# VectorE's numbering of extra tiles and of token places, spread over the second to the fifth expert

**Profile.** The page is one execution under the profiler, slowest core; times in us unless marked ns, Lnnn a source line. Parts: engine busy times, 40 slices in busy tenths (PEclk is TensorE's granted clock), DMA queues, the critical chain, the costliest instruction groups (busy, mean ns, idle before and its releaser), DMA issues.

```text
span 809.2 us, 9944 instructions
## 1 busy us (share of the span) xinstructions
PE 778.2 (96%) x3973; PEld 612.7 (76%) x3973; DVE 604.8 (75%) x827; ACT 430.4 (53%) x477; POOL 96.6 (12%) x152
## 2 busy tenths in 40 slices
PE   2999999999999999999999999999999999999994
PEld 2588987889988888888767888777777777777763
DVE  4899999973556484471447468999989899998967
ACT  5644733323286132353454133777887878778742
POOL 6000011010000000000010000117201011000560
PEclk9999999999999999999999989999999999999998
DMA  9604135944974426232030285999999999999982
GB/s 253 216 4 169 63 89 164 137 147 157 320 289 173 170 102 259 99 110 104 1 105 1 105 321 218 340 396 330 327 371 393 404 400 402 400 391 406 376 161 105
DMA packets 44703, 181.68 MB, mean 225 GB/s; under 512 B 8496, under 2 KB 12656, under 8 KB 38192
## 3 DMA queue, kind: packets, MB, share of 16 engines
q1 hardware_dynamic: 36496, 155.46, 53.7%
q0 software_dynamic: 6560, 20.44, 9.1%
q10 hardware_dynamic: 1600, 5.13, 1.6%
HBM read 167.00 MB, written 17.95 MB: 229 GB/s over the span
## 4 chain that ended last, share of the span: by engine, by line
PE 88%; DVE 4%; DMA 4%; ACT 2%; issue 1%; SPq 0%; DVEq 0%
PE bank L1731 84%; PE bank L1734 4%; DMA slot<-in_w_in_dram 2%; DMA slot<-in_glu_w_dram 2%; DVE slot_r L1076 1%; DVE areg L1076 1%; DVE areg_r L1076 1%; ACT slot_r L737 0%; ACT memreg L837 0%; DVE hreg L1076 0%; ACT greg_r L902 0%; ACT slot_r L833 0%; ACT hreg_r L840 0%; SPq L451 0%; DVE slot L1080 0%
## 5 line engine op out<-in xcount | busy, mean ns | idle before, releaser
L1731 PE MATMUL bank<-slot_r 128*128 128x512 f32 (+1 forms) x672 | 206.6, 372 | 0.2 <-DVE slot_r L1076 0.2
L1731 PE MATMUL bank<-slot_r,greg_r 128*96 128x512 f32 (+1 forms) x416 | 153.1, 393 | 0.0
L1731 PEld LDWEIGHTS bank<-slot_r 128*128 128x128 f32 x672 | 122.1, 189 | 22.3 <-issue 0.6
L1076 DVE TENSOR_TENSOR slot_r<-slot,kvreg_r 128x2048 fp32r<-128x2048 f32 x48 | 109.5, 2285 | 14.0 <-ACT kvreg_r L932 13.6
L1076 DVE TENSOR_TENSOR slot_r<-slot,ureg_r 128x2048 fp32r<-128x2048 f32 x48 | 109.3, 2285 | 8.9 <-ACT ureg_r L932 8.3
L932 ACT ACTIVATE kvreg_r<-slot 128x2048 fp32r<-128x2048 f32 x48 | 91.8, 1915 | 20.1 <-PE bank L1731 20.1
L932 ACT ACTIVATE ureg_r<-slot 128x2048 fp32r<-128x2048 f32 x48 | 91.9, 1915 | 16.9 <-PE bank L1731 15.7
L1731 PEld LDWEIGHTS bank<-slot_r,greg_r 128*96 128x96 f32 (+1 forms) x416 | 71.4, 172 | 23.6 <-issue 0.5
L1076 DVE TENSOR_TENSOR slot_r<-slot,slot_r 128x2048 fp32r<-128x2048 f32 x35 | 78.6, 2287 | 12.7 <-ACT slot_r L737 9.9
L1731 PE MATMUL bank<-ureg_r,greg_r 128*96 128x512 f32 x256 | 83.4, 396 | 0.0
L1731 PE MATMUL bank<-kvreg_r,greg_r 128*96 128x512 f32 x256 | 83.4, 397 | 0.0
(11 more groups left out here) (282 smaller groups left out, 1234.3 us busy)
## 6 DMA issues: line engine op xcount, KB each, us to landing
slot<-in_exp_w_dram SPq DMA_DIRECT2D x48, 2048.0 KB, 18.4
slot<-in_w_in_dram SPq DMA_DIRECT2D x6, 2048.0 KB, 9.3
slot<-in_x_wkv_dram SPq DMA_DIRECT2D x4, 2048.0 KB, 11.1
y_d<-greg ACTq DMA_DIRECT2D x13, 384.0 KB, 10.0
gate_d<-greg POOLq DMA_DIRECT2D x16, 256.0 KB, 3.9
greg<-gate_d SPq DMA_DIRECT2D x2, 2048.0 KB, 7.2
slot<-in_w_out_dram SPq DMA_DIRECT2D x2, 2048.0 KB, 10.0
slot<-in_x_wq_dram SPq DMA_DIRECT2D x2, 2048.0 KB, 10.2
```

The lines of the kernel that those rows point to most:

```text
L1076: return V.tensor_tensor(out=o_, in0=a, in1=b, op=op)
L1731: return nc.tensor.matmul(o_, lhsT=l_, rhs=r_, start=first, stop=last)
```

**Old kernel.**

| what | value |
| --- | --- |
| median of 3 runs | 811.28 us |
| profiled execution, its own time | 811.24 us |
| its span | 809.2 us |
| busy: TensorE, VectorE, ScalarE, GpSimd | 778.2, 604.8, 430.4, 96.6 us |
| chain that ended last | TensorE 88%, VectorE 4%, DMA 4%, ScalarE 2% |
| 600 to 700 us: busy TensorE, VectorE | 100.00, 90.62 us |
| hidden transposes of the third, the fourth expert start | 548.68, 566.37 us |
| `early_slots` in the third expert | 554.65 to 555.71 us |
| a `selection` (for the last expert) | 643.98 to 645.63 us |
| GpSimd's first, last list write | 545.25, 561.34 us |

**Reference program.**

```python
g_idx = argmax(z @ rg_w + rg_b)                 # 1 of 4 groups
top_v, top_i = top_k(e_logits of that group, 2) # 2 of its 4 experts
top_w = softmax(top_v); g_gate = softmax(g_logits)[g_idx]
for e in range(16):
    hid = silu(z @ w1[e]) * (z @ w3[e])
    out = out + comb[:, e:e+1] * (hid @ w2[e])  # comb: gate times weight, 0 where e is not chosen
```

**Patch.** The block between router and loop becomes four functions. Only `turned_masks` is still called ahead of the loop. `number_tiles` is called at the end of the second expert (e = 1), `number_slots` at the third (e = 2), `rows_of_tiles` at the fourth (e = 3), and `early_slots` moves from e = 2 to e = 4. The masks e64 move to other columns, as their old ones are written by the experts' hidden rows. The operations themselves are the same.

```diff
-        e64 = [ar(400 + 64 * i, 64)... for i in range(8)]
+        e64 = [ar(at_, 64)... for at_ in (1340, 1404, 1468, 1532, 1596, 1660, 1724, 400)]
...
-            link(ts(n16[1], n16[0], CAP + 0.5, ALU.is_gt))
...
+            def number_tiles():
+                link(ts(n16[1], n16[0], CAP + 0.5, ALU.is_gt))
+                for k in range(2, -(-SEQ // CAP)):
+                    link(V.scalar_tensor_tensor(out=n16[1], in0=n16[0], scalar=CAP * k + 0.5, in1=n16[1], op0=ALU.is_gt, op1=ALU.add))
+                link(V.tensor_copy(pre[0][:, 16:], n16[1]))
+                for s, sh in enumerate((1, 2, 4, 8)):
+                    link(tt(pre[s + 1][:, 16:], pre[s][:, 16:], pre[s][:, 16 - sh:32 - sh], ALU.add))
+                link(tt(n16[7], incl, n16[1], ALU.subtract))
+                link(ts(n16[7], n16[7], NE - 1.0, ALU.add, float(CAP), ALU.mult))
+                link(tt(n16[7], n16[7], base_id, ALU.subtract))
+            def number_slots():
+                link(ts(e64[4], x64, CAP - 0.5, ALU.is_gt))
+                link(tt(e64[4], e64[4], ts4(n16[7]), ALU.mult))
+                link(tt(e64[4], e64[4], ts4(base_id), ALU.add))
+                link(tt(e64[4], e64[4], x64, ALU.add))
+                for n in range(2):
+                    link(tt(e64[5], e64[4], e64[1 + n], ALU.mult))
+                    link(V.tensor_reduce(out=slot_f[:, n, :], in_=e64[5], axis=AX.X, op=ALU.add))
+                V.tensor_copy(slot_i[:, :, :], slot_f).then_inc(slots_ready, 1)
+            def rows_of_tiles():
+                link(tt(o_lt, incl.unsqueeze(1).to_broadcast([P, N_OVER, NE]), o_k, ALU.is_lt))
...
+                V.tensor_copy(tile_i[:, 0:N_OVER + 1], tile_row[:, 0:N_OVER + 1]).then_inc(tiles_ready, 1)
+            def turned_masks():
+                for n in range(2):
+                    ins = V.tensor_copy(turn_m[:, n, :, :], e64[1 + n][:, :, N_BACK:NE])
+                link(ins)
+            turned_masks()
...
                 if N_BACK < e:
                     turn_lo(e - 1)
+                if e == 1:
+                    number_tiles()
                 if e == 2:
+                    number_slots()
+                if e == 3:
+                    rows_of_tiles()
+                if e == 4:
                     early_slots()
```

More of the change, by code:

```diff
@@ L166, in bass_hybrid_decoder_layer @@
         q4 = [ar(200 + 16 * i, 16).rearrange("p (t n) -> p t n", t=NT) for i in range(10)]
-        e64 = [ar(400 + 64 * i, 64).rearrange("p (t n) -> p t n", t=NT) for i in range(8)]
+        e64 = [ar(at_, 64).rearrange("p (t n) -> p t n", t=NT) for at_ in (1340, 1404, 1468, 1532, 1596, 1660, 1724, 400)]
         x64 = ar(912, 64).rearrange("p (t n) -> p t n", t=NT)
@@ L1552, in _ @@
             ins.then_inc(turn_w_ready, 1)
-            link(ts(n16[1], n16[0], CAP + 0.5, ALU.is_gt))
[L1555 to L1559, removed]
-            incl = pre[4][:, 16:]
@@ L1562, in _ @@
[L1562 to L1578, removed]
@@ L1581, in _ @@
-            for n in range(2):
-                ins = V.tensor_copy(turn_m[:, n, :, :], e64[1 + n][:, :, N_BACK:NE])
-            link(ins)
+            incl = pre[4][:, 16:]
+            def number_tiles():
[8 more added lines that the diff above has]
+                link(tt(n16[7], n16[7], base_id, ALU.subtract))
@@ new lines, in rows_of_tiles @@
+            def rows_of_tiles():
+                link(tt(o_lt, incl.unsqueeze(1).to_broadcast([P, N_OVER, NE]), o_k, ALU.is_lt))
+                link(V.tensor_reduce(out=tile_row[:, 0:N_OVER], in_=o_lt, axis=AX.X, op=ALU.add))
+                link(V.tensor_copy(tile_row[:, N_OVER:N_OVER + 1], incl[:, NE - 1:NE]))
+                link(ts(tile_row[:, 0:N_OVER], tile_row[:, 0:N_OVER], NE - 1.0, ALU.min))
+                V.tensor_copy(tile_i[:, 0:N_OVER + 1], tile_row[:, 0:N_OVER + 1]).then_inc(tiles_ready, 1)
```

**Effect.** Change in run time: +0.73%.

The change made the kernel slower: 818.10 us (median of 7 runs, 813.39 to 819.57) against 811.36 us (median of 7, 809.76 to 812.62), a ratio of 1.0073 with a 95% interval of 1.0054 to 1.0093. That is 6.7 us more by the medians. The profiled execution took 819.57 us with a span of 817.6, so it is the slowest of the seven; before, it was 811.24 with a span of 809.2. The busy times hardly moved: TensorE 778.2 to 780.2 us, VectorE 604.8 to 605.6, GpSimd 96.6 to 101.3. Most of the time went into waits of TensorE.

A forecast was written before the change was run, and what follows sets the result against it. TensorE was taken to bound the expert stage. Stops from VectorE's moved pieces cost 2.0 us, the first expert's shorter wait gains 0.5: 1.5 us more, 812.7 us, range 810.7 to 814.4.

The forecast's parts named there:

- The bound: Expert stage: TensorE is busy throughout 600 to 700 us; VectorE, 90% busy, matters only where TensorE waits for it.
- The gain of 0.5 us: First expert: its 0.59 us wait for hid shrinks with VectorE 6 us earlier; at most about 0.5 us comes back.
- VectorE's price: Inside the expert loop: pieces inserted where VectorE's lead is thin stop TensorE, cost 2.0 us.
- a slack of 1.76 us: At an expert's row split: 1.24 us to spare and about 0.52 us vanishing in idle time; longer insertions stop TensorE.
- stops of 0.95, 0.36 and 0.72 us: TensorE stops in the loop: tile numbering 0.95 us, slot numbering 0.36, tile rows with the first selection 0.72.
- cost less gain: Whole kernel: cost 2.0 us in the loop, gain 0.5 us at the first expert, 1.5 us more.
- The step that failed: GpSimd's list and gathers: list starts about 10 us later, gathers still land ahead of their transposes.
- The strongest way to the other side: Expert loop: VectorE's idle time swallows the pieces, only the 0.5 us gain is left, 810.8 us; same 0.54, faster 0.07.

**Why the prediction was wrong.**

**Main cause of the measured outcome.** The change makes the tokens' places ready only at the end of the third expert, so GpSimd starts its list 11.6 us later (556.88 instead of 545.25 us), issues the seventh expert's gather at 585.72 instead of 571.89, and TensorE stands still for 5.35 us waiting for it, then works at half clock until about 606 us. With that delay alone put into the old kernel, and no VectorE work moved, it took 817.01 us against 811.54 (+5.5 us). With VectorE's order as changed, but GpSimd not waiting for its list to land ahead of that gather, the kernel took 812.20 us, not told apart from the old one (ratio 1.0012, 0.9995 to 1.0029). So by the medians about 5.9 us of the 6.7 (818.10 - 812.20) are the late list. VectorE's own part is the 0.7 us that are left; the interval leaves room for anything from nothing to 2.4 us.

**The bound was read rightly.** TensorE bounds the expert stage, and a change on VectorE only matters where TensorE waits. Right; the loss is TensorE's idle time and clock, its busy time grew by 2.0 us of 778.2. But the chain to that wait runs through GpSimd and a DMA.

**The gain of 0.5 us was there.** The forecast said that the first expert's wait for its hidden product would go. It went (0.59 us to none; from the second expert's transposes to the hidden transposes it took 4.84 us, before 5.48).

**VectorE's price was about right, in part by luck.** The forecast allowed each inserted piece a slack of 1.76 us and came to stops of 0.95, 0.36 and 0.72 us, 2.0 in all. The trace has idle times of 0.90, none and 0.56 us. Counted as delay of the next expert's transposes, with the late list made harmless, they cost 1.13 us (563.20 - 544.38, less the 17.69 of an expert) and 0.80 us (599.80 - 580.89, less the 18.11 of the kernel before), 1.93 in all. So the first and the third were put somewhat too low, and the second was put at 0.36 us too much, and these errors nearly cancel. The second fitted in after all: VectorE came to it 0.26 us earlier than to the early slots of the kernel before (554.39 against 554.65), while TensorE, just stopped, was 0.29 us later (549.25 against 548.96). With the late list made harmless, the stretch from the second to the eighth expert's transposes was 1.25 us longer in the profiled executions, where cost less gain was put at 1.5.

**The step that failed.** The prediction put GpSimd aside with "GpSimd's list starts about 10 us later, but its gathers still land ahead of their transposes". The first half was right, 11.6 us. The second was wrong: the gather landed 16.8 us after its issue, at 602.5 us, with its transposes due about 597. The error was in the reserve, the time between a gather's landing and its use, which was never put down as a term. In the kernel before, the gather was issued at 571.89, took 15.4 us to land and was needed at 595.95: 8.6 us of reserve. A delay of 11.6 us is over that without any slower DMA. On top the list's own path grew by 2.2 us between its first write and the gather (28.8 us instead of 26.6) and the landing by 1.4 (16.8 instead of 15.4), while the transposes themselves were due some 1.25 us later (597.2 instead of 595.95). The sum is the wait: 11.6 + 2.2 + 1.4 - 8.6 - 1.25 = 5.35 us. Prices must be taken from issue to landing: GpSimd's own line for this gather shows 0.96 us before the change, and the data came 15.4 us after its start. The Trainium skill, page "Perfetto Trace Analysis", section "DMA Instruction — SWDGE (GPSIMD)", says that the profile's end of such an instruction is when the descriptors are generated, not when the data has moved; the two numbers here agree.

**The strongest way to the other side.** It said that VectorE's idle time would swallow the pieces, at 810.8 us. The traces say no: even with the list made harmless TensorE stopped twice, and the experts took 1.25 us longer. The medians alone (812.20 against 811.54 us) don't decide it. The range, 810.7 to 814.4 us, was drawn around VectorE's terms alone, and the larger side, above 814.4 us, had no mechanism in it. That is where the time came out.

**The price of a stop.** The half clock behind the wait was left out altogether: 1.8 us in the profiled execution (6.8 us behind at the seventh expert's transposes, 8.5 at the eighth's; the granted clock was 0.50 from 600 to 606 us). The page "TensorE: Matmul & The Clock Gate" of the Trainium skill, section "What's actually happening", calls the throttled state the default that activity releases; the fall to 0.50 in the 5.35 us of idle time and the return past 606 us agree. The two short waits of the changed kernel, 0.90 and 0.56 us, came with no fall of the clock: the two profiled stretches of 20 us around them were granted 1.00 and 0.99, the latter with the start of the long idle time in it.

**What stays open.** The changed kernel's runs spread over 6.2 us (813.39 to 819.57), and only the slowest has a trace. Whether the fastest had a shorter wait for the gather, or only a better clock ahead of the experts, is not known. The clock ahead of the experts doesn't make the loss in the profiled execution: there it was at the lower level for some 3.4 us, and for some 7 us in the kernel before.

**What to carry to other kernels.**

When work is moved later, follow every signal that it gives to the next DMA, and write down a reserve for each: issue time plus landing time against the moment the data is used. An engine that is idle most of the time (GpSimd here, 12% busy) can still carry the critical path, since its program is worked off in order: what stands behind the delayed wait is delayed too, needed or not. Moving the read-back of a list that nobody wanted yet behind the ninth expert's gather took 5.9 us off the changed kernel. And a stop of TensorE costs more than its own length once the clock falls: here 5.35 us of idle time and 1.8 us behind it.

**What the runs showed of the hardware.**

- Small transfers are slow to land while weights stream at a DMA share near 1.0. The eight list writes took a median of 8.2 us each to land in the changed kernel (6.8 to 9.6), the list's load 11.0 us and gathers of 96 rows 11.3 to 16.8 us between 580 and 610 us. The gather issued at 501.04, of as many rows, landed in 4.3 us; the DMA share was 0.30 from 500 to 504 us and 0.52 from 504 to 508. The Trainium skill, page "DMA: Bandwidth & Descriptors", section "Issuing engines are not separate DMA queues", says that transfers of all issuing engines run on the same 16 DMA engines and interleave; these landing times are in keeping with it, though no run here took the weights away.
- TensorE's granted clock also falls ahead of the experts, in the router's stretch of 48 small matmuls (128x20), at a time that differs between the five profiled executions, and stays low into the 128x512 matmuls behind them. TensorE is busy throughout by the profile, so idle time isn't the only thing that a fall follows. In the kernel that reads the list back later:

```profile
478.00:480.00 2.00, 2.00 (x20) 2.00 (x19) 1.68 (x10) 1.36 (x3) 0.00 (x0) 1.00 0.82 303
480.00:482.00 2.00, 2.00 (x12) 2.00 (x11) 2.00 (x5) 0.00 (x0) 0.00 (x0) 0.52 1.09 467
...
488.00:490.00 2.00, 2.00 (x7) 1.52 (x6) 1.73 (x11) 1.11 (x3) 0.00 (x0) 0.50 1.02 434
490.00:492.00 2.00, 2.00 (x10) 1.64 (x9) 1.31 (x8) 1.43 (x1) 0.00 (x0) 0.92 1.00 418
```

  It lasts from 480 to 490 us there, and about 7 us in the kernel before (0.76 in the stretch from 480 to 482, 0.50 to 0.53 from 482 to 488). The second expert's transposes begin at 510.33 against 507.76. The changed kernel had it for 3 to 4 us (480 to 490 us: 0.83 granted on average). TensorE does the same work up to there in all five kernels, yet these transposes begin between 506.57 and 510.33 us. Of these 3.8 us some 0.5 stand already at 424 us, ahead of the router. That a spread of this sort lies in the runs of every kernel is likely but not shown, as each kernel has one trace.
- With both numberings behind the second expert TensorE stopped for 0.94 us and, some 6 us later, for 1.85 us; then the clock was at the lower level for 3 to 4 us (0.54 granted from 554 to 556 us, 0.61 from 556 to 558). In the changed kernel stops of 0.90 and 0.56 us, 36 us apart, were followed by no such fall.
